# High and low input in one 512-column matmul for the gate and up products, with the two PSUM halves added afterwards

## The edit

The high and low inputs of a block now lie in one buffer, so that one matmul of 512 columns multiplies the high weights by both and writes the results side by side into the two halves of a bank. The matmul of low weights by high input adds into the first half. ScalarE copies the second half into a buffer in SBUF (`FT`), VectorE adds it to the first half and then multiplies by the norm. The change acts on the gate and up products of all three feed-forward blocks (132 slots); the down products and all other stages stay.

```diff
--- before.py
+++ after.py
@@ -230,7 +230,8 @@
                 "p (a b) -> p a b", a=KD) for i in range(3))
         WHI = sb("w_hi", [P, SPLIT_SLOTS, 1024], F32R)
         WLO = sb("w_lo", [P, SPLIT_SLOTS, 1024], F32R)
-        AH, AL = sb("a_hi", [P, KD, T], F32R), sb("a_lo", [P, KD, T], F32R)
+        AHL = sb("a_hi_lo", [P, 2, KD, T], F32R)
+        AH, AL = AHL[:, 0, :, :], AHL[:, 1, :, :]
         BH, BL = sb("b_hi", [P, KD, T], F32R), sb("b_lo", [P, KD, T], F32R)
         RAW = sb("w_raw", [P, RAW_SLOTS, 1024])
         H = sb("h", [P, KD, T])
@@ -331,6 +332,7 @@
         FS = area(9728, 6, T)
         FC = area(11264, 4, T)
         FA = area(12288, 2, T)
+        FT = area(6144, 2, T)
         COS, SIN, RT, POSF = (area(12800 + T * i, T) for i in range(4))
         POSI = area(15232, T).bitcast(I32)
         CQ, CK = area(13824, T), area(14080, T)
@@ -765,12 +767,15 @@
                 for f in range(NF + 1):
                     if f < NF:
                         for g in range(2):
-                            out = acc_take((name, 2 * f + g))[:, 0:T]
+                            out = acc_take((name, 2 * f + g)).rearrange("p (a b) -> p a b", a=2)
                             slot_ready(s)
                             for k in range(KD):
                                 if f == 0 and g == 0:
                                     pe.wait_ge(*at(("a_lo", tag, k)))
-                                ins = three(out, blocks(s, k), pair(A, k), k == 0, k == KD - 1)
+                                w = blocks(s, k)
+                                mm(out, w[0], AHL[:, :, k, :], start=k == 0, stop=False, skip_group_check=True)
+                                ins = mm(out[:, 0, :], w[1], AH[:, k, :], start=False, stop=k == KD - 1,
+                                         skip_group_check=True)
                             ins.then_inc(*inc("product_done", ("slot", s), (name, f, g)))
                             s += 1
                             if f == 0 and g == 0:
@@ -1418,6 +1423,11 @@
                         for g in range(2):
                             ahead(s)
                             s += 1
+                            act.wait_ge(*at((name, f, g)))
+                            if f:
+                                act.wait_ge(*at(("ft_used", tag, f - 1, g)))
+                            do(FT[:, g, :], acc((name, 2 * f + g))[:, T:2 * T], ACT.Copy).then_inc(
+                                *inc("ffn_half_out", ("ft", tag, f, g)))
                             if conv is not None:
                                 act.wait_ge(*at(("fs", tag, f, g)))
                                 if f >= 2:
@@ -2013,8 +2023,10 @@
                                 dve.wait_ge(*at(("fa", tag, f - 3)))
                             x = FS[:, 2 * (f % 3) + g, :]
                             t = (name, 2 * f + g)
-                            v.tensor_tensor(x, acc(t)[:, 0:T], R[:], ALU.mult).then_inc(
-                                *inc("ffn_scaled", ("fs", tag, f, g), ("acc", t)))
+                            dve.wait_ge(*at(("ft", tag, f, g)))
+                            step(v.tensor_tensor(x, acc(t)[:, 0:T], FT[:, g, :], ALU.add), ("acc", t), ("ft_used", tag, f, g),
+                                 label="ffn_halves")
+                            v.tensor_tensor(x, x, R[:], ALU.mult).then_inc(*inc("ffn_scaled", ("fs", tag, f, g)))
                             if conv is not None:
                                 c = FC[:, 2 * (f % 2) + g, :]
                                 dve.wait_ge(*at(("fc", tag, f, g)))
```

## What the kernel has to compute

```python
def _swiglu(hn, w_gate, w_up, w_down):
    return (jax.nn.silu(hn @ w_gate) * (hn @ w_up)) @ w_down

def conv_ffn(h, w_up, conv_w, conv_b, w_down):
    S = h.shape[1]
    u = h @ w_up
    up = jnp.pad(u, ((0, 0), (CONV_WIDTH_2 - 1, 0), (0, 0)))
    c = conv_b
    for i in range(CONV_WIDTH_2):
        c = c + up[:, i:i + S] * conv_w[i]
    gate, val = c[..., :D_FF_2], c[..., D_FF_2:]
    return (jax.nn.silu(gate) * val) @ w_down
...
    # in each layer, after its mixer and its cross attention
    h = h + _swiglu(_rmsnorm(h, norm_ffn_g[l]), w_gate[l], w_up[l], w_down[l])
    h = h + conv_ffn(rmsnorm(h, norm_ffn_g[layer]), ffn_w_up[layer], ffn_conv_w[layer],
                     ffn_conv_b[layer], ffn_w_down[layer])
```

## The kernel as it stood

| | before |
|---|---|
| median of 3 runs | 1316.5 us (1315.27 to 1318.75) |
| the profiled execution: its time, its span | 1314.05 us, 1312.3 us |
| TensorE matmuls busy | 1230.2 us, 94%, x9112 |
| TensorE weight loads busy | 1142.8 us, 87% |
| VectorE busy | 845.7 us, 64% |
| ScalarE busy | 668.2 us, 51% |
| GpSimd busy | 260.2 us, 20% |
| DMA | 187.90 MB, mean 143 GB/s |
| granted TensorE clock, mean of the span | 0.981 |
| chain that ended last | PE 79%, DVE 10%, ACT 5%, issue 4% |

### Its profile

One profiled execution on the slowest core, in us unless ns is written; L12 is line 12 of the kernel. 1 busy time (PEld: TensorE's weight loads), 2 busy tenths in 40 slices (PEclk: granted clock), 3 DMA queues, 4 the chain that ended last, 5 costly groups with the idle time before them and its releaser, 6 DMA issues.

```text
span 1312.3 us, 22738 instructions
## 1 busy us (share of the span) xinstructions
PE 1230.2 (94%) x9112; PEld 1142.8 (87%) x9112; DVE 845.7 (64%) x1429; ACT 668.2 (51%) x1136; POOL 260.2 (20%) x160
## 2 busy tenths in 40 slices
PE   6999799989999999979998899999899988999997
PEld 5777689979899999958888699999788887899996
DVE  2899766565564454437777577777555476777775
ACT  4352634355454444446456655555555556555554
POOL 5000000012122222212112022222222120222221
PEclk9999999989999999989999899999999998999999
DMA  8323322225256555524334255555443341555550
GB/s 314 111 96 113 128 84 94 97 80 162 96 182 191 181 185 181 178 79 129 113 113 161 64 177 180 191 182 183 149 133 113 126 161 64 162 192 180 182 183 37
DMA packets 51225, 187.90 MB, mean 143 GB/s; under 512 B 5680, under 2 KB 5808, under 8 KB 50736
## 3 DMA queue, kind: packets, MB, share of 16 engines
q1 hardware_dynamic: 51120, 186.44, 43.6%
HBM read 185.37 MB, written 1.05 MB: 142 GB/s over the span
## 4 chain that ended last, share of the span: by engine, by line
PE 79%; DVE 10%; ACT 5%; issue 4%; DMA 1%; POOL 1%; SPq 0%; DVEq 0%; ACTq 0%
PE banks L395 60%; PE banks L426 5%; ACT w_hi L1026 2%; PE banks L467 2%; DVE w_lo L1543 1%; DVE a_lo L1555 1%; PE banks L452 1%; DVE h L1886 1%; PE banks L589 1%; PE banks L823 1%; PE banks L518 1%; PE banks L599 1%; PE banks L837 1%; ACT squares L1041 1%; PE banks L605 1%
## 5 line engine op out<-in xcount | busy, mean ns | idle before, releaser
L2276 POOL TENSOR_TENSOR w_lo<-w_raw,w_hi 128x1024 fp32r<-128x1024 f32 x99 | 241.2, 2437 | 1026.1 <-ACT w_hi L1026 1026.1
L395 PE MATMUL banks<-a_hi,w_hi 128*128 128x256 f32 x1432 | 412.2, 288 | 4.5 <-DVE a_lo L1555 2.6
L1026 ACT ACTIVATE w_hi<-w_raw 128x1024 fp32r<-128x1024 f32 x313 | 328.7, 1051 | 153.2 <-PE banks L395 153.1
L395 PE MATMUL banks<-a_lo,w_hi 128*128 128x256 f32 x1432 | 405.8, 283 | 0.0
L395 PE MATMUL banks<-a_hi,w_lo 128*128 128x256 f32 x1432 | 405.6, 283 | 0.0
L1543 DVE TENSOR_TENSOR w_lo<-w_raw,w_hi 128x1024 fp32r<-128x1024 f32 x214 | 264.3, 1235 | 85.4 <-ACT w_hi L1026 85.1
L395 PEld LDWEIGHTS banks<-a_hi,w_hi 128*128 128x128 f32 x1432 | 275.5, 192 | 8.7 <-DVE a_lo L1555 4.3
L395 PEld LDWEIGHTS banks<-a_lo,w_hi 128*128 128x128 f32 x1432 | 275.6, 192 | 0.3
L395 PEld LDWEIGHTS banks<-a_hi,w_lo 128*128 128x128 f32 x1432 | 275.3, 192 | 0.0
L395 PE MATMUL banks<-b_hi,w_hi 128*128 128x256 f32 x880 | 254.5, 289 | 21.5 <-DVE h L1886 7.0
L395 PE MATMUL banks<-b_hi,w_lo 128*128 128x256 f32 x880 | 251.1, 285 | 0.0
(11 more groups left out here) (336 smaller groups left out, 1405.7 us busy)
## 6 DMA issues: line engine op xcount, KB each, us to landing
w_raw<-in_weights SPq DMA_DIRECT2D x342, 512.0 KB, 3.5
h<-in_x SPq DMA_DIRECT2D x1, 1024.0 KB, 5.4
arena<-in_mem SPq DMA_DIRECT2D x1, 1024.0 KB, 13.3
early<-in_mem SPq DMA_DIRECT2D x1, 1024.0 KB, 14.9
out_h<-h SPq DMA_DIRECT2D x2, 512.0 KB, 2.7
cons<-in_cons SPq DMA_DIRECT2D x1, 962.0 KB, 8.1
arena<-in_late SPq DMA_DIRECT2D x1, 448.0 KB, 4.5
pars<-in_pars SPq DMA_DIRECT2D x1, 290.5 KB, 2.8
```

The lines of the kernel that those rows point to most:

```text
L395: ins = mm(out, l, r, start=start and n == 0, stop=stop and n == 2, skip_group_check=check)
L1026: do(WHI[:, n % SPLIT_SLOTS, :], RAW[:, n % RAW_SLOTS, :], ACT.Copy).then_inc(*inc("w_hi_made", ("w_hi", n)))
L2276: g.tensor_tensor(WLO[:, n % SPLIT_SLOTS, :], RAW[:, n % RAW_SLOTS, :], WHI[:, n % SPLIT_SLOTS, :].bitcast(F32), ALU.subtract).then_inc(*i ...
```

## A guess before measuring

TensorE was taken to set the feed-forward pace, with VectorE nearly full in the two convolution blocks, whose loop would exceed TensorE's. Sum: 1316.5 - 3.5 + 8.8 + 2.5 = 1324.3 us, predicted 1324, range 1310 to 1335.

## Timing with the edit

The edit cost 5.0% of the run time.

| | before | after |
|---|---|---|
| median | 1315.9 us (1312.49 to 1318.75, 4 runs) | 1380.7 us (1380.06 to 1383.59, 4 runs) |
| ratio, 95% interval | | 1.0495 (1.0472 to 1.0518) |
| the profiled execution: its time, its span | 1314.05, 1312.3 us | 1383.59, 1381.8 us |
| TensorE matmuls busy | 1230.2 us, x9112 | 1246.6 us, x8056 |
| VectorE busy | 845.7 us | 943.6 us |

The account below looks back on a forecast made before the run.

Parts of the forecast that it names:

- TensorE-bound, 8.64 us per index; the new matmuls make it 8.48: Feed-forward blocks: two of three 256-column matmuls become one of 512, saving 0.16 us per TensorE-bound index f.
- First block gains 3.5 us: First feed-forward block: ScalarE and VectorE have room for the added operations, so 22 x 0.16 = 3.5 us gained.
- The loop of a convolution block (one index f) becomes 8.84 us: Two convolution blocks: VectorE's 6.04 us plus the other half's 2.80 us exceed 8.64; 44 x 0.20 = 8.8 us lost.
- Each block's last down product waits up to 0.9 us longer: Each block's end: the last down product waits for the later last activation; 2.5 us in all, an estimate.
- The other side: the loop's idle times absorb the additions, 1308 us: Idle times absorb additions; 66 indices at TensorE's new pace: 10.6 less 2.5 gives 1308.4 us; over 0.3% faster: 0.17.

## Afterwards

### Why the prediction was wrong

The forecast was 1324 us, within 1310 to 1335; 1380.7 us were measured, 65 us above the kernel before. The direction was right, the size was off by a factor of eight.

**The main cause of the slowdown** is a wait of VectorE for GpSimd. Before, the multiplication by the norm read the product from PSUM. With an addition in front that writes to SBUF, both its inputs lie in SBUF. For the up products of the two convolution blocks, in 21 of 22 indices f, it falls into the 2.4 us in which GpSimd subtracts to get the low part of the next gate weights, and it ends only 0.28 us after GpSimd: 1.92 us instead of 0.42. One index takes 9.98 us there, set by VectorE, against 8.64 before, set by TensorE. That makes 55 us of the 65 between the first and the last gate product of the two blocks. Not all of the 55 is the wait: with the sum left in PSUM and multiplied from there, and nothing else changed, the multiplication took 0.42 us under a running GpSimd, an index 8.85 us and the kernel 1332.5 us, 48 us less; the kernel before took 1313.7 us beside it. So the wait is worth 48 us; the rest of the loss, 19 us against the kernel before, belongs to the added copy and addition, against which the new matmuls save 9 us. With GpSimd's operation cut to 8 columns the multiplication from SBUF took 0.42 us too, and the kernel 1314.5 us in a single run; there GpSimd's 2.4 us in front of the gate weights are gone too, so the single multiplication is the proof and the total a bound.

The Trainium skill, "SBUF — State Buffer", section "Who interferes with whom", says that a VectorE instruction with two SBUF inputs contends with a GpSimd instruction that reads SBUF, while one with at most one SBUF input, outside the 2-port perf modes, does not, and that the later of the two waits until the other is through. This case's traces agree: 1.92 against 0.42 us, and in all 42 meetings of the two convolution blocks the multiplication ended 0.27 to 0.29 us after GpSimd.

The steps of the prediction, one by one:

- *TensorE-bound, 8.64 us per index; the new matmuls make it 8.48.* The mechanism held where TensorE sets the pace, the size was 0.11 to 0.12 us per index rather than 0.16. A long and a short matmul take 0.353 us together instead of 0.35, and the estimate came from 512-column starts 0.23 us apart, read to two digits. With the new matmuls alone the kernel gained 9.0 us; 66 x 0.16 would be 10.6.
- *First block gains 3.5 us.* It gained 0.9: 2.8 us between its first and its last gate product, where VectorE's addition fits in, less 1.9 us that its start and its end give back.
- *The loop of a convolution block (one index f) becomes 8.84 us: 6.04 from VectorE's first operation on the up product to that on the next gate product, 2.80 for the other half.* This is the step that failed, in one term. The half of 6.04 us is the half of before plus one addition, so it still holds the up product's multiplication as it was when it read PSUM, at 0.42 us. The change moved its input to SBUF, and in that place GpSimd is running: 1.92 us. The tap behind it, which had waited for GpSimd before (0.80 us), then takes 0.48, so the half grows by 1.50 - 0.32 = 1.18 us, and 8.84 + 1.18 = 10.02, close to the 9.98 measured. The rest of the sum was right: once the multiplication reads PSUM again, the loop measures 8.85 us, 6.01 and 2.84.
- *Where it could have been seen.* In the trace before, the second tap, which has two SBUF inputs, took 0.48 us for gate products and 0.80 us for up products, and there too it ended 0.28 us after GpSimd. The scaling from PSUM in the same GpSimd operation took 0.42 us. The two rows together gave the rule. The price follows from them: GpSimd's 2.40 us and the 0.28 behind it, less the 0.75 us between GpSimd's start and the multiplication's in the kernel after, are 1.93 us.
- *Each block's last down product waits up to 0.9 us longer.* In the second layer's block it waited 1.7 us before, 4.4 us after, and 3.0 us with the multiplication from PSUM, so +2.7 and +1.3. The start of a block was left out of the sum: in the same block ScalarE's copy and the addition now stand behind its table load of 1.28 us, and the first tap comes 3.17 us after the norm's exponential (750.11 to 753.28), against 1.73 before (744.97 to 746.70).
- *The other side: the loop's idle times absorb the additions, 1308 us.* They did not. Even when the multiplication no longer waited for GpSimd the loop was 8.85 us, above TensorE's 8.52, and the kernel 1332.5 against 1304.7 us with the matmuls alone. Of those 28 us, 17 lie between the first and the last gate product of the two convolution blocks, and about 9 more from there to the blocks' starts and ends. Where GpSimd was hardly busy at all, the loop was 8.48 us: the copy and the addition alone would have fitted into it.

With the old matmuls and only the new copy, addition and multiplication, the kernel took 1381.9 us, and with the new matmuls and the old multiplication from PSUM 1304.7 us, against 1313.7 before. So nothing of the loss comes from the matmuls.

### What to carry to other kernels

When a change moves an operand of a VectorE operation from PSUM to SBUF, count its SBUF inputs and look at what GpSimd does at that moment: under a GpSimd operation of 2.4 us, two SBUF inputs cost 1.5 us here, and one costs nothing. A partial sum can stay in PSUM, written back in place, for the price of the plain addition (0.43 us). And where a line's mean duration lies above its median, read the slow instances beside the other engines' timelines before pricing anything near them.

### What the runs showed of the hardware

- VectorE's wait for GpSimd is counted in the duration of the operation, not as idle time before it: the waits view names no GpSimd operation as releaser of VectorE in these rows, and the operation reads as 1.92 us busy. VectorE's busy time rose by 98 us for 132 more operations of 0.42 us (56 us). Such waiting accounts for the rest: the multiplications read 67 us busier than before, the second tap 17 us less, and smaller lines together some 8 us less.
- GpSimd did not slow down in these meetings: its subtraction of 1024 columns took 2.39 to 2.41 us in the rows read here, under VectorE's waiting multiplication, under one that reads PSUM, and in the kernel before.
- Where VectorE's operation with two SBUF inputs was running first, it was GpSimd's that took longer. In the kernel before, GpSimd's subtraction of 961.83 took 3.20 us and ended 2.26 us after VectorE's:

```profile
961.54 1.23 DVE L1543 TENSOR_TENSOR w_lo<-w_raw,w_hi 128x1024 fp32r<-128x1024 f32 x1
961.83 3.20 POOL L2276 TENSOR_TENSOR w_lo<-w_raw,w_hi 128x1024 fp32r<-128x1024 f32 x1 [6.53 <-ACT w_hi L1026]
```

- Moving columns from two matmuls of 256 into one of 512 saves about 7 ns of the 0.36 us that a tile's three matmuls took.
